# Hybrid attention block on eight cores: eleven of 21 weight tiles are no longer copied to bf16 in DRAM

**Profile.** How to read it: one execution, slowest core, us unless ns; L and a number is a source line. 1 busy time by engine, 2 the same in 40 slices (tenths; PEclk the granted TensorE clock), 3 DMA queues, 4 the chain that set the end, 5 groups by cost and what they waited for, 6 DMA issues and landing times.

```text
span 2296.9 us, 36716 instructions; the slowest of 8 cores (2285.8 to 2296.9 us)
## 1 busy us (share of the span) xinstructions
PE 2227.6 (97%) x11952; PEld 1134.5 (49%) x11952; DVE 1230.9 (54%) x2150; ACT 1223.4 (53%) x2380; POOL 234.8 (10%) x418
## 2 busy tenths in 40 slices
PE   4899999999999999999999999999999999999998
PEld 2454555555555555555555554444444444444443
DVE  4777777777777789667866662121212121121433
ACT  5686878778787888777888883111111111112322
POOL 3111111211110101010100001000000100000000
PEclk9999999999999999999999999999999999999999
DMA  8789899999986656798999886544455645538472
GB/s 239 156 119 137 116 136 126 133 135 123 143 120 110 110 99 118 144 163 148 162 166 170 152 157 129 83 75 70 76 83 81 104 73 83 83 61 219 138 242 102
DMA packets 611544, 291.88 MB, mean 127 GB/s; under 512 B 561904, under 2 KB 588912, under 8 KB 604704
## 3 DMA queue, kind: packets, MB, share of 16 engines
q1 hardware_dynamic: 562016, 192.19, 45.8%
q0 software_dynamic: 49344, 97.35, 27.0%
HBM read 219.55 MB, written 27.79 MB: 108 GB/s over the span
## 4 chain that ended last, share of the span: by engine, by line
PE 86%; DMA 4%; DVE 4%; issue 3%; ACT 2%; SPq 0%; DVEq 0%; ACTq 0%; POOLq 0%
PE psB L626 27%; PE psB L757 10%; PE psA L757 10%; PE psB L659 9%; PE psA L687 8%; PE psA L775 5%; PE psB L775 5%; PE psA L709 5%; PE psA L806 4%; PE psB L806 4%; DMA wr<-x 1%; DMA wt<-x 1%; ACT p L861 1%; DMA vr<-w_out 1%; DMA wt<-p 1%
## 5 line engine op out<-in xcount | busy, mean ns | idle before, releaser
L626 PE MATMUL psB<-u,wr 128*128 128x512 bf16 x3328 | 840.9, 380 | 1.8 <-ACT u L829 1.4
L861 ACT ACTIVATE p<-psA 128x1024 bf16<-128x1024 f32 x512 | 524.5, 1025 | 164.2 <-PE psA L687 92.6
L626 PEld LDWEIGHTS psB<-u,wr 128*128 128x128 bf16 x3328 | 320.5, 98 | 348.1 <-issue 7.0
L687 PE MATMUL psA<-kx,qx 96*128 96x512 bf16 (+7 forms) x1216 | 313.8, 346 | 5.1 <-ACT p L861 3.4
L861 ACT ACTIVATE p<-psA,ssq 128x1024 bf16<-128x1024 f32 x236 | 262.9, 1114 | 93.1 <-PE psA L709 89.3
L757 PE MATMUL psB<-u,wr 128*128 128x512 bf16 x1024 | 228.2, 381 | 2.6 <-DVE p L1103 2.6
L757 PE MATMUL psA<-u,wr 128*128 128x512 bf16 x1024 | 226.2, 379 | 0.0
L1265 POOL DMA_DIRECT2D wr<-w_in x189 | 105.1, 567 | 724.6 <-PE psA L757 404.2
L687 PEld LDWEIGHTS psA<-kx,qx 96*128 96x128 bf16 (+1 forms) x1216 | 117.1, 98 | 112.5 <-issue 7.2
L1055 DVE TENSOR_TENSOR p<-p 128x2048 bf16<-128x2048 bf16 x128 | 156.8, 1225 | 13.3
L757 PEld LDWEIGHTS psB<-u,wr 128*128 128x128 bf16 x1024 | 100.4, 98 | 124.6 <-issue 5.8
(11 more groups left out here) (196 smaller groups left out, 2706.3 us busy)
## 6 DMA issues: line engine op xcount, KB each, us to landing
wr<-w_in POOLq DMA_DIRECT2D x65, 512.0 KB, 5.9
wt<-x SPq DMA_DIRECT2D x16, 1024.0 KB, 7.6
wr<-w_in POOLq DMA_DIRECT2D x124, 128.0 KB, 6.7
wr<-w_proj POOLq DMA_DIRECT2D x31, 512.0 KB, 6.1
wr<-w_copy POOLq DMA_DIRECT2D x84, 128.0 KB, 3.2
w_copy<-w_in POOLq DMA_DIRECT2D x80, 128.0 KB, 6.1
u<-x SPq DMA_DIRECT2D x10, 1024.0 KB, 6.5
out<-u SPq DMA_DIRECT2D x9, 1024.0 KB, 8.6
```

Source lines behind the costliest of these rows:

```text
L626: r = eng.matmul(PS[BANK[x]][:, :], lhsT=w[:, kc, :], rhs=u_tokens(kc, x[2] * BS, BS), start=(kc == 0), stop=(kc == KC - 1))
L687: return eng.matmul(ps[:, c0:c1], lhsT=QX[m][0:hi, q0:q0 + 128], rhs=KX[h % 2][m][0:hi, k0 + c0:k0 + c1], **flags)
L861: eng.activation(out=dst[:, half * 1024:(half + 1) * 1024], in_=pair(i), func=AF.Exp, scale=scale, accum_out=asum(T, m, half)).then_inc(*u ...
```

**Old kernel.**

- time, median of 3 runs: 2298.31 us (2295.44 to 2306.76)
- profiled execution, its own time: 2298.4 us
- its span on the slowest core: 2296.9 us (cores 2285.8 to 2296.9)
- granted TensorE clock, by core: 0.997 to 0.999
- PE busy: 2227.6 us (97%)
- DVE, ACT busy: 1230.9 us (54%), 1223.4 us (53%)
- software queue: bytes, share of 16 engines: 97.35 MB, 27.0%
- hardware queue: bytes, share of 16 engines: 192.19 MB, 45.8%
- chain that ended last: PE 86%, DMA 4%, DVE 4%, issue 3%, ACT 2%

**Computes.**

```python
u = rms_norm(h, norm_g)
z = u @ w_in                                    # 2048 x 10752
aq, ak, av, ag, bq, bk, bv, bg, gm = split(z)
# branch A: 8 heads, two softmax maps each, ALiBi from both sides
p = softmax(q @ k.T * scale - slope * |i - j|)
oa = rms_norm((p[0] - lam * p[1]) @ v, a_subln_g) * (1 - lam_init) * silu(ag)
# branch B: 8 query heads over 2 key/value heads, normed q and k, axial rotary positions
ob = softmax(rope(norm(bq)) @ rope(norm(bk)).T * scale) @ bv * silu(bg)
ya, yb = oa @ w_proj_a, ob @ w_proj_b
ga, gb = split(sigmoid(gm))
h = h + (ga * ya + gb * yb) @ w_out
out = rms_norm(h, final_g)
```

**Modification.** Ten tiles are copied in place of 21 (20 of `w_in` and one of `w_proj`). Those that are kept are gB0, qB1, vB1, gB1, qB2 and kB1, and the four that open the step behind branch B (ga, gb, yz, ga). gB2 to gB7 and qB3 to qB7, eleven tiles, are loaded straight from `w_in` as float32 in four quarters. After each load of the ring in branch A the next two tiles of probabilities pass without a copy; the copies still begin with the tile T = 4, one quarter each.

```diff
@@ -457,7 +457,7 @@
 WSLOT, WBEFORE = weight_slots()
 
 
-COPIED = [k for k in WORDER[:N_RING + NW] if k[0] in ("gB", "ga", "gb", "yz") or k[0] in ("qB", "kB", "vB") and k[1] > 0]
+COPIED = [("gB", 0), ("qB", 1), ("vB", 1), ("gB", 1), ("qB", 2), ("kB", 1)] + WORDER[N_RING:N_RING + NW]
 COPY_T0 = 4
 
 
@@ -1287,14 +1287,18 @@
             positions(KX[1][m], kaug_d, "dk1", m)
         pool.wait_ge(*of("xb", NB - 3))
         ring(3)
-        at = 4
-        for n in range(4 * len(COPIED)):
-            T = COPY_T0 + n
+        at, n, rest = 4, 0, 0
+        for T in range(COPY_T0, 128):
             while WBEFORE[WORDER[at]][0] in ("k", "q", "v", "g") and DONE_ROW.get(WBEFORE[WORDER[at]] + (3,), -1) < 4 * T:
                 ring(at)
-                at += 1
-            pool.wait_ge(*of("wn", T))
-            copy_quarter(n)
+                at, rest = at + 1, 2
+            if rest:
+                rest -= 1
+            elif n < 4 * len(COPIED):
+                pool.wait_ge(*of("wn", T))
+                copy_quarter(n)
+                n += 1
+        assert n == 4 * len(COPIED)
         for i in range(at, len(WORDER)):
             ring(i)
             if WORDER[i] == ("yz", 1, 3):
```

**Estimate beforehand.** The prediction took TensorE to set the time in branch A and the middle of branch B. Its sum was 2298 - 1 (branch A) + 10 (branch B) = 2307 us, range 2294 to 2332 us.

**Effect.** Change in run time: +0.4%.

The changed kernel is slower by 0.4%: ratio to the kernel before 1.004, 95% interval 1.003 to 1.0051, which is 9 us on 2300. The medians over 15 executions each, 2313.52 and 2299.97 us, lie further apart because they hold executions in which cores of one die ran at a lower clock; the ratio leaves those out. In the profiled execution the slowest core has a span of 2312.8 us, the fastest one 2287.4 us; before it was 2296.9 and 2285.8 us. So the least disturbed core hardly moved, and the others spread.

A forecast was written before the change was run, and what follows sets the result against it.

The forecast's parts named there:

- both terms of the sum: Branch A was put at -1 us and branch B at +10 us, added to 2298 us.
- TensorE sets the time in both branches: TensorE was taken as the limit: busy 789.8 of 800 us in branch A, 269.5 of 270 us in mid-branch B.
- Branch A is relieved and gives 0 to 2 us: Branch A loses 44 copy quarters of about 1.1 us of all DMA engines each; counted as 0 to -2 us.
- the 10.2 us of idle time: TensorE's idle time in branch A, taken as the most it could win there; most of it waits on engines.
- Branch B is loaded and costs 6 to 20 us: In branch B, 44 float32 quarters add 26 us or more of DMA, delaying probability transposes: +6 to +20 us, likeliest +10.
- the 274 us in 270: From gB2 to gB7 in branch B, DMA demand becomes 274 us or more in 270, so transposes slip at least 4 us.
- The strongest other side: Busy share is elastic, branch B's slip hides in buffers, branch A keeps a small gain: 2296 us; no separate chance given.

**Why the total came out and its reasons did not.**

The forecast was 2307 us from 2298, a ratio of 1.004, and the measured ratio is 1.004. The agreement is luck: both terms of the sum were wrong. The loss that was expected in branch B did not come, and one of about the same size that was not expected came in branch A.

**Main cause.** The change took away the pacing between two weight loads in branch A. In the tiles that pass without a copy GpSimd no longer waits for a normalised tile, and the second load of each close pair went out 7.5 us behind the first in place of 12.5 us. In the profiled execution 13 transposes of probabilities on six of the eight cores, issued between such loads, took 11 to 19 us; ScalarE waited for their buffers and TensorE for ScalarE, 14.4 us on the slowest core against 3.4 us before. With that one wait put back into the changed kernel the ratio to the kernel before was 0.9979 (0.995 to 1.0008). In the kernel before, with the second load of each pair moved up in front of its two copy quarters and nothing else changed, the ratio was 1.0068 (1.0037 to 1.0099). The profiles are of one execution each, and a kernel with the old order in branch A also had one with 7.7 us less busy time there; it is the timed ratios that carry the cause.

**TensorE sets the time in both branches.** This held: it is busy for 789.8 of 800 us in branch A before, and the loss came through its waits.

**Branch A is relieved and gives 0 to 2 us.** This step failed, in its sign. I counted 44 quarters fewer and took fewer transfers to mean fewer waits. The DMA share did fall, from 0.87 to 0.77, and yet TensorE lost 10.8 us of busy time in those 800 us (789.8 to 779.0). With the pacing put back the share was 0.74 and TensorE was busy for 789.5 us, so the mean share does not tell the two apart; what differs is how close the loads stand. The diff showed it: in the old loop every step waits for a tile, in the new one the steps of a rest do not, and nothing of that was in the forecast. The forecast also took most of the 10.2 us of idle time for waits on engines and not on transfers. The largest of them, 3.4 us for an exponential, stood behind a transpose of 13.7 us that ScalarE waited for: the path of the later loss was in the trace before. The 10.2 us are a ceiling on the gain, and nothing bounded what could be added.

**Branch B is loaded and costs 6 to 20 us.** The amount was nearly right, the price was not. The software queue took 58 us in place of 34, 24 us more where 26 or more were forecast, and the share of the middle of branch B went from 0.92 to 1.02, as the 274 us in 270 had said. But on the slowest core TensorE waited 0.4 us for transposes in front of the products with the values, where the forecast had put the loss, and the kernel before with nothing changed but the float32 loads of branch B measured a ratio of 0.9995 (0.9978 to 1.0012), at the most 3 us. The step that failed reads a share of 1 of the 16 DMA engines as the capacity. In stretches of 2 us in branch A the share was 1.43 and 1.78, so it adds up the times of packets that are under way together, and 1.00 does not mean that no more fits. A transpose of 13.3 us at 1262 us did no harm either: ScalarE's only wait for a transpose in branch B was 1.2 us on that core, and the largest sum of such waits on any core was 4.5 us. The program has up to seven probability buffers there and three in branch A; that this is what hides it was read from the code and not tried.

**The strongest other side.** It said that the slip in branch B hides in the buffers, branch A keeps a small gain and the time is 2296 us. In branch B that came true: no run shows a cost there. The whole of it fits the changed kernel with its pacing put back, at 0.998 of the time before; a gain is not shown, as the interval holds 1.

**What a long wait costs beyond its length.** One of the two long waits of the slowest core after, 6.1 us, was followed by about 6 us of work at a granted clock of 0.50, some 3 us more. The Trainium skill, "TensorE: Matmul & The Clock Gate", section "What's actually happening", states that the clock has two levels, 2.4 GHz and 1.2 GHz, and that recent activity decides between them; by that rule, the trace agrees, with 1.00 before the wait, 0.50 behind it, and 0.94 as the mean of the 2 us in which the clock came back.

**Why a transfer of another queue stretches a transpose.** The weight loads go through the software queue and the transposes through the hardware queue, and both move on the same 16 engines: the median landing of a transpose was 6.9 us in branch A before (200 to 400 us), 5.7 us there after the change, and 4.8 us in branch B before. The Trainium skill, "DMA: Bandwidth & Descriptors", section "Queues, rings and completion order", states that each DMA engine takes turns between the queues that have work for it, a packet at a time. The medians fit that, as they fall with the software queue's share of the same stretches (32.6%, 24.5% and 7.3%). No run here shows the order of single packets, and why a median of about 6 us becomes 17 us with two loads 7.5 us apart, and not on every core, stays open. Nor is 12.5 us a safe distance: at that distance single transposes beside a pair took up to 13.7 us in the kernel before, and 16.1 us in the kernel before with branch B's loads in float32. In the profiled execution of the latter they were not even rarer than in the changed kernel (18 over 10 us in branch A's chains of the eight cores, against 14, and four before), and its longest single wait for an exponential was 4.8 us against 7.5 us. How much closer loads change the frequency, and how much the length, stays open.

**What to carry to other kernels.**

A wait that stands before a small transfer can be the pacing of the large ones behind it: when the transfer is dropped, keep the wait, or look at how far apart the next issues then stand. Where other engines wait for each single transfer, look at what else is in flight beside it and not at the mean share of a stretch: in branch A a share of 0.77 went with a loss while two loads stood 7.5 us apart, and 0.74 with none once they were 12 us apart, and in branch B a share of 1.02 cost nothing that was measured. When a forecast comes out to the microsecond, look whether the time was lost where it said.

**What the runs showed of the hardware that was not expected.**

- The DMA share of a stretch can be over 1: 1.02 over 270 us and 1.78 over 2 us, with queues' packets under way at once.
- One transpose of a 128 x 2048 tile took 16.95 us beside two float32 weight loads 7.5 us apart, where the median is 5.7 us. With the same distance put into the kernel before, the longest took 20.4 us.
- A wait of 6.1 us was followed by about 6 us of TensorE work at a granted clock of 0.50, some 3 us on top.
- The metric is that of the slowest of eight cores with the same program. In one execution the changed kernel's cores spread over 25.4 us (2287.4 to 2312.8), before over 11.1 us (2285.8 to 2296.9): the long transposes fall on different cores at different pairs. In each of the five profiled executions (before, after and the three experiments) the slowest core is the one whose TensorE waited longest for exponentials: 3.4, 14.4, 3.5, 17.0 and 10.5 us.
